# Expert chunks in ten places split by kind, the last two experts interleaved, the last chunk in four loads, the final norm by banks

### What does this kernel compute?

```python
def moe_ffn(h, w_router, b_router, w_gate_up, b_gate_up, w_down, b_down):
    ...
    for e in range(N_EXPERTS):        # 32 experts, w_gate_up[e] 1024x2048, w_down[e] 1024x1024
        y = clamped_swiglu(hf @ w_gate_up[e] + b_gate_up[e]) @ w_down[e] + b_down[e]
        out = out + combine[:, e:e + 1].astype(hf.dtype) * y

x = x + moe_ffn(rms_norm(x, norm_ffn[l]), ...)
return rms_norm(x, norm_final)
```

### What does the change do?

Ten places instead of eight: eight for gate and up chunks (two experts), two for down chunks (one expert). The two new places lie over memory of the mixers (`chunk8` from `pbuf` on, `chunk9` over `onsa`, `opool`, `omem` and `x_sb`), and the small buffers of the expert loop move elsewhere. Gate and up of expert n+2 are requested when gate and up of n have been multiplied, down of n+1 when down of n has. In the last two experts gate and up of the last are multiplied ahead of both down products of the last but one; the last chunk comes as four loads; the last norm works on banks of 512 columns, with its table of ScalarE loaded earlier.

```diff
+GATE_CHUNKS = 4
+PLACES = 10
...
+        chunk8, chunk9 = sb("chunk8", [P, 4, D], at=top[0]), sb("chunk9", [P, 4, D], at=late_at)
+        chunks = [ring[:, i] for i in (0, 1, 2, 3)] + [ring[:, i] for i in (5, 6, 7)] + [chunk9[:, :, :], ring[:, 4], chunk8[:, :, :]]
...
+        def place_of(n, i):
+            return GATE_CHUNKS * (n % 2) + i if i < GATE_CHUNKS else 2 * GATE_CHUNKS + i - GATE_CHUNKS
...
# SyncE, ahead of the loop
-            for i in range(3, SHARED // 2):
-                load_chunk(sp, 0, i, i)
+            load_chunk(sp, 0, 0, 3)
+            load_chunk(sp, 0, 0, 4)
+            load_chunk(sp, 0, 0, 5)
             for j in range(SHARED // 2, RING):
                 for i in range(2):
                     computed(sp, last_use(*CHUNKS[len(CHUNKS) - RAW + 2 * j - SHARED + i]))
-                load_chunk(sp, j // EXPERT_CHUNKS, j % EXPERT_CHUNKS, j)
+                load_chunk(sp, 1, 1, j - SHARED // 2)
+            sp.wait_ge(s_xadd, 1)
+            load_chunk(sp, 1, 1, 3)
...
# SyncE, in the loop
-            def load_next(n, j):
-                e = n + (j + RING) // EXPERT_CHUNKS
-                sp.wait_ge(e_mul, n * EXPERT_CHUNKS + (j + 1))
-                load_chunk(sp, e if isinstance(e, int) else e % NE, (j + RING) % EXPERT_CHUNKS, j % RING)
+            def load_next(n, q, ahead):
+                for i in range(GATE_CHUNKS if ahead else 0):
+                    sp.wait_ge(e_mul, n * EXPERT_CHUNKS + (i + 1))
+                    load_chunk(sp, expert_of(n + 2), q + 2, i)
+                for i in range(GATE_CHUNKS, EXPERT_CHUNKS):
+                    sp.wait_ge(e_mul, n * EXPERT_CHUNKS + (i + 1))
+                    load_chunk(sp, expert_of(n + 1), q + 1, i)
...
# SyncE, the down chunks of the last expert
+            n = more_rounds * NE + (NE - 2)
+            for i in range(2):
+                sp.wait_ge(e_mul, n * EXPERT_CHUNKS + (EXPERT_CHUNKS + 2 + i + 1))
+                if i == 0:
+                    load_chunk(sp, (n + 1) % NE, UNROLL - 1, GATE_CHUNKS)
+                else:
+                    src = chunk_source((n + 1) % NE, GATE_CHUNKS + 1)
+                    for r in range(4):
+                        sp.dma_start(chunks[PLACES - 1][:, r, :], src[:, D * r:D * (r + 1)]).then_inc(part_landed[r], 16)
...
# TensorE, the last two experts
+            def last_two(n):
+                par = UNROLL - 1
+                gate_up(n - 1, par - 1, lambda i: chunk_landed(pe, n - 1, par - 1, i))
+                gather(n)
+                turn_weights(n - 1, par - 1)
+                pe.wait_ge(e_y, n)
+                scatter(1, 0)
+                turn_rows(n - 1, True)
+                scatter(1, 1)
+                turn_tokens(n)
+                gate_up(n, par, lambda i: chunk_landed(pe, n, par, i))
+                pe.wait_ge(e_at, n)
+                w = chunk_landed(pe, n - 1, par - 1, 4)
+                for r in range(4):
+                    m = halves(Y_BANK, aT[:, r, 0, :], w[:, r, :], r == 0)
+                m.then_inc(e_mul, 1)
+                turn_weights(n, par)
+                turn_rows(n, False)
+                w = chunk_landed(pe, n - 1, par - 1, 5)
+                for r in range(4):
+                    m = halves(Y_BANK, aT[:, r, 1, :], w[:, r, :], False)
+                m.then_inc(e_mul, 1)
...
+                w = chunk_landed(pe, n, par, 4)
+                for r in range(4):
+                    m = halves(Y_BANK, aT_last[:, r, 0, :], w[:, r, :], r == 0)
+                m.then_inc(e_mul, 1)
+                for r in range(4):
+                    pe.wait_ge(part_landed[r], 16)
+                    m = halves(Y_BANK, aT_last[:, r, 1, :], chunks[PLACES - 1][:, r, :], False)
...
# VectorE, the last norm
-                variance(12, 9 + t, 5 + t, (t, t + 1))
-                dve.scalar_tensor_tensor(y_out(t), ps[:, 2 * t:2 * t + 2, :].rearrange("p b n -> p (b n)"), stat[:, 12 + t:13 + t],
-                                         gfin[:, :], ALU.mult, ALU.mult).then_inc(s_fin, 1)
+            def weigh_rows(b):
+                dve.wait_ge(s_ss, 9 + b)
+                at = slice(512 * (b % 2), 512 * (b % 2) + 512)
+                dve.tensor_tensor(y_out(b // 2)[:, at], ps[:, b, :], gfin[:, at], ALU.mult).then_inc(s_yg, 1)
...
+            dve.tensor_scalar(y_out(1), y_out(1), stat[:, 13:14], None, ALU.mult).then_inc(s_fin[1], 1)
```

More of the change, by code:

```diff
@@ L123 @@
 GATE_BANK, UP_BANK, TOKEN_BANK, Y_BANK = 4, 5, 6, 7
-assert len(CHUNKS) % RAW == 0 and UNROLL * EXPERT_CHUNKS % RING == 0 and NE % UNROLL == 0
+assert len(CHUNKS) % RAW == 0 and UNROLL % 2 == 0 and NE % UNROLL == 0
 def job_order():
@@ L302, in build @@
         selb = sb("selb", [P, NT, NE], BF16)
+        eq_at = top[0]
         eq4 = sb("eq4", [P, NT, TOPK, NE])
@@ L337, in build @@
         raw_landed = [sem(f"raw_landed{i}") for i in range(RAW)]
-        ring_landed = [sem(f"ring_landed{i}") for i in range(RING)]
+        ring_landed = [sem(f"chunk_landed{i}") for i in range(PLACES)]
+        s_xadd = sem("x_added")
         s_ident, s_const, s_cst1 = sem("in_ident"), sem("in_const"), sem("in_const_rope")
@@ L357, in build @@
         s_init = sem("expert_memory_zeroed")
-        s_fin, s_out = sem("final_rows"), sem("out_stored")
+        s_fin, s_out = [sem(f"final_rows{t}") for t in range(NT)], sem("out_stored")
         s_sum, s_cnt = sem("squares_added"), sem("counted")
@@ L366, in build @@
         e_y, e_sc = sem("y_copied"), sem("scattered")
+        part_landed = [sem(f"last_chunk_landed{i}") for i in range(4)]
+        s_last, s_yg = sem("last_block_scattered"), sem("rows_weighted")
         def place(name):
@@ L415, in build, with chunk_source, load_chunk @@
         out_d = out[0].rearrange("(t p) d -> p t d", p=P)
[L417 to L420 removed]
+        def place_of(n, i):
+            return GATE_CHUNKS * (n % 2) + i if i < GATE_CHUNKS else 2 * GATE_CHUNKS + i - GATE_CHUNKS
+        def chunk_source(e, i):
+            src, k = (w_gu, i) if i < GATE_CHUNKS else (w_dn, i - GATE_CHUNKS)
             src = src[e] if isinstance(e, int) else src[bass.ds(e, 1)].rearrange("a p k n -> (a p) k n")
[L422 to L425 removed]
+            return src[:, k, :]
+        def load_chunk(eng, e, par, i):
+            c = place_of(par, i)
+            return eng.dma_start(chunks[c].rearrange("p k n -> p (k n)"), chunk_source(e, i)).then_inc(ring_landed[c], 16)
         def chunk_landed(eng, n, par, i):
[L429 to L433, removed]
+            c = place_of(par, i)
+            if i < GATE_CHUNKS:
+                eng.wait_ge(ring_landed[c], n * 8 + (16 * (par // 2 + 1) - 8 * par))
+            else:
+                eng.wait_ge(ring_landed[c], n * 16 + 16)
+            return chunks[c]
         def y_out(t):
@@ L519, in _ @@
             with sp.Fori(0, more_rounds * (NE // UNROLL) + (NE // UNROLL - 1)) as i:
[L520 to L523, removed]
+                for q in range(UNROLL):
+                    load_next(i * UNROLL + q, q, True)
+            for q in range(UNROLL - 2):
+                load_next(more_rounds * NE + (NE - UNROLL + q), q, True)
+            n = more_rounds * NE + (NE - 2)
[3 more added lines that the diff above has]
+                    load_chunk(sp, (n + 1) % NE, UNROLL - 1, GATE_CHUNKS)
+                else:
+                    src = chunk_source((n + 1) % NE, GATE_CHUNKS + 1)
+                    for r in range(4):
+                        sp.dma_start(chunks[PLACES - 1][:, r, :], src[:, D * r:D * (r + 1)]).then_inc(part_landed[r], 16)
             for t in range(NT):
-                sp.wait_ge(s_fin, t + 1)
+                sp.wait_ge(s_fin[t], 1)
                 sp.dma_start(out_d[:, t, :], y_out(t)).then_inc(s_out, 16)
@@ L814, in part_logits @@
                     k = 4 * half + c
-                    m = pe.matmul(o[NE * c:NE * (c + 1), 0:P], wrt[:, k, :], accT[:, t, k, :],
+                    m = pe.matmul(o[NE * c:NE * (c + 1), 0:P], wrt[:, k, :], accT[:, half, c, :],
                                   start=(half == 0), stop=(half == 1), skip_group_check=True, tile_position=(0, NE * c))
@@ L888, in scatter, with gate_up @@
                 m.then_inc(e_sc, 1)
-            def expert(n, par, last):
+            def gate_up(n, par, landed):
                 pe.wait_ge(e_bs, n + 1)
@@ L897, in expert @@
                 for i in range(4):
-                    w = chunk_landed(pe, n, par, i)
+                    w = landed(i)
                     for r in range(2):
@@ L903, in expert, with turn_weights @@
                     m.then_inc(e_mul, 1)
-                if not last:
-                    gather(n + 1)
+            def turn_weights(n, par):
                 pe.wait_ge(e_g, n + 1)
@@ L910, in expert, with turn_rows @@
                 m.then_inc(e_gt, 1)
-                pe.wait_ge(e_y, n + 1)
-                scatter(n - 1, 1 - par % 2, 0)
+            def turn_rows(n, gathered):
                 pe.wait_ge(e_act, n + 1)
-                if not last:
```

(136 more changed lines are left out.)

51 lines of the change are left out of this document (31 added, 20 removed).

### What did one profiled run look like?

How to read it: one execution, slowest core, us unless ns; L and a number is a source line. 1 busy time by engine, 2 the same in 40 slices (tenths; PEclk the granted TensorE clock), 3 DMA queues, 4 the chain that set the end, 5 groups by cost and what they waited for, 6 DMA issues and landing times.

```text
span 1186.8 us, 13533 instructions
## 1 busy us (share of the span) xinstructions
PE 1124.8 (95%) x5463; PEld 492.9 (42%) x5463; DVE 261.5 (22%) x541; ACT 177.2 (15%) x386; POOL 24.5 (2%) x47
## 2 busy tenths in 40 slices
PE   8999999989999999999999999999999999999996
PEld 5988778633333333333333333333333333333331
DVE  1435664351111112111111111111111111111112
ACT  2422332021111111111111111111111111111112
POOL 0430000000000000000000000000000000000000
PEclk9999999999999999999999999999999999999999
DMA  9653524768999999999999999999999999999994
GB/s 314 242 172 144 213 72 142 274 240 337 431 431 430 432 431 431 432 431 431 431 430 433 431 431 432 431 431 432 431 432 431 431 433 431 431 430 431 431 430 206
DMA packets 51763, 440.85 MB, mean 371 GB/s; under 512 B 9862, under 2 KB 11192, under 8 KB 27160
## 3 DMA queue, kind: packets, MB, share of 16 engines
q1 hardware_dynamic: 50836, 438.94, 88.6%
q0 software_dynamic: 528, 0.92, 0.3%
q10 hardware_dynamic: 372, 0.62, 0.2%
HBM read 439.02 MB, written 1.05 MB: 371 GB/s over the span
## 4 chain that ended last, share of the span: by engine, by line
PE 62%; DMA 29%; DVE 6%; ACT 2%; issue 1%; DVEq 0%; SPq 0%; ACTq 0%
PE ps L865 37%; DMA ring<-in_w_gate_up 29%; PE ps L538 9%; PE ps L780 2%; PE ps L796 2%; DVE a_sb L1420 2%; PE ps L886 2%; DVE g_sb L1416 1%; DVE g_sb L1412 1%; PE ps L917 1%; PE ps L586 1%; ACT s_sb L1112 1%; PE ps L879 1%; PE ps L712 1%; PE ps L603 1%
## 5 line engine op out<-in xcount | busy, mean ns | idle before, releaser
L865 PE MATMUL ps<-ring,xe 128*64 128x512 f32 x2048 | 455.7, 597 | 32.1 <-DMA ring<-in_w_gate_up 32.1
L865 PEld LDWEIGHTS ps<-ring,xe 128*64 128x64 f32 x2048 | 144.8, 137 | 325.1 <-issue 249.6
L865 PE MATMUL ps<-ring,aT 128*64 128x512 f32 x1024 | 226.8, 595 | 0.0
L1412 DVE TENSOR_SCALAR g_sb<-ps 128x512 f32<-128x512 f32 x32 | 22.1, 692 | 759.4 <-PE ps L865 759.4
L865 PEld LDWEIGHTS ps<-ring,aT 128*64 128x64 f32 x1024 | 70.7, 137 | 133.9 <-issue 133.1
L538 PE MATMUL ps<-bufB,raw 128*128 128x256 f32 x512 | 112.8, 379 | 0.0
L538 PEld LDWEIGHTS ps<-bufB,raw 128*128 128x128 f32 x512 | 96.3, 190 | 12.6
L1112 ACT ACTIVATE s_sb<-g_sb 128x512 f32<-128x512 f32 x32 | 20.1, 629 | 506.1 <-DVE g_sb L1412 506.1
L886 PE MATMUL ps<-y_sb,scat 64*128 64x512 f32 x264 | 74.2, 640 | 0.7 <-ACT y_sb L1122 0.7
L865 PE MATMUL ps<-bufB,onehot 128*64 128x512 f32 x256 | 60.4, 592 | 0.1
L1122 ACT ACTIVATE y_sb<-ps 128x512 f32<-128x512 f32 x32 | 19.1, 597 | 206.8 <-PE ps L865 206.8
(11 more groups left out here) (226 smaller groups left out, 592.3 us busy)
## 6 DMA issues: line engine op xcount, KB each, us to landing
ring<-in_w_gate_up SPq DMA_DIRECT2D x128, 2048.0 KB, 30.5
ring<-in_w_down SPq DMA_DIRECT2D x64, 2048.0 KB, 35.0
raw<-in_w_in SPq DMA_DIRECT2D x18, 1024.0 KB, 7.2
raw<-in_w_out SPq DMA_DIRECT2D x4, 1024.0 KB, 4.8
raw<-in_w_mem_kv SPq DMA_DIRECT2D x2, 1024.0 KB, 6.5
raw<-in_w_up_nsa SPq DMA_DIRECT2D x4, 512.0 KB, 6.3
raw<-in_w_in SPq DMA_DIRECT2D x2, 560.0 KB, 11.8
x_sb<-in_x SPq DMA_DIRECT2D x2, 512.0 KB, 4.1
```

Source lines behind the costliest of these rows:

```text
L865: m = pe.matmul(ps[SLOTS * h:SLOTS * (h + 1), bank, :], lhs, rhs[:, 512 * h:512 * (h + 1)], start=start, stop=True, skip_group_check=True)
L1412: dve.tensor_scalar(g_sb[:, :], ps[:, GATE_BANK, :], LIMIT, None, ALU.min).then_inc(e_g, 1)
```

### How fast was the old version?

| What | Value |
|---|---|
| time, median of 3 | 1188.8 us |
| profiled execution, its own time | 1189.76 us |
| its span | 1186.8 us |
| PE busy over the span | 1124.8 us (95%) |
| DMA, mean over the span | 371 GB/s |
| loads of expert chunks | 192 of 2 MB |
| PE waits for expert chunks (gate and up) | 32.1 us in 37 waits |
| PE starts on the first expert chunk | 267.3 us |
| `ACT_TABLE_LOAD` after the last down product | 1177.33 us, 1.28 us long |
| last VectorE operation starts, takes | 1182.50 us, 1.28 us |

### Did it help?

About level: a run takes 0.31% more time than it did.

The changed kernel takes 1193.55 us (median of 7 runs, 1191.12 to 1194.96) and the kernel before, on the same chip, 1189.11 us (7 runs, 1188.8 to 1190.83): ratio 1.0031, 95% interval 1.002 to 1.0042. The change makes the kernel slower by about 0.3%, 4.4 us. The profiled execution took 1192.23 us with a span of 1190.1 us, against 1189.76 and 1186.8 us before.

A forecast was written before the change was run, and what follows sets the result against it. The prediction took DMA, full at 430 GB/s, to bound the expert loop at 29.2 us an expert against TensorE's 27.0. A head gain of 9.7 us and a tail loss of 10.5 gave +0.8, so 1189.5 us, range 1186.5 to 1192.0.

The forecast's parts named there:

- DMA is the limit of the loop, and two more chunks fit into its idle time ahead of the loop, worth 9.7 us: Head: about 10 us of DMA idle before the loop takes two chunks, putting everything behind them 9.7 us earlier.
- From the wait for down of the expert before the last two: Tail: wait ends at 1121.9 us; TensorE then works until 1164 us, when the last down product's first half is requested.
- the forecast's 1125.4: Tail: end of the half down product (3.5 us) that TensorE needs after the wait ending at 1121.9 us.
- The last load takes 7.6 us and lands at 1176.5: End: second half of the last down product, requested at 1168.5 us, lands at 1176.5; last quarter multiplied by 1177.5.
- DMA runs dry for over 10 us, which takes the gain back: Tail: late requests leave DMA empty for over 10 us; loss of 10.5 us in the sum against 9.7 gained.
- 42 us from the wait to the first late request: Tail: TensorE's work from 1121.9 to 1164 us: 3.5, 20.0, a 0.5 wait for copied tokens, 14.5 and 3.5 us.
- The norm by banks is even: Last norm: saves about the table load's overhang, but has four squares and an extra pass; counted as even.
- Sum +0.8 us, within 0.2%: Whole kernel: -9.7 + 10.5 = +0.8 us, giving 1189.5 us; chance of same 0.70.
- the forecast's upper end: Whole kernel: slower, at 1192 us, if the tenth chunk isn't in before the loop starts; chance of slower 0.13.

The follow-up runs named there:

- the fastest kernel: Changed kernel with the ten places as one ring in order of use, unrolled by ten, and the old order of the last two experts: 1185.62 us, ratio 0.996.
- the three kernels unrolled by ten: Changed kernel unrolled by ten, without further rounds: places split by kind 1196.31 us; places in order of use 1190.89 us; the latter with the plain end 1185.62 us.

### Why was the prediction right or wrong?

The kernel was forecast at 0.8 us over the kernel before and took 4.4 us more. The main cause of the measured 4.4 us: the two more places do bring the stream of chunks 9.9 us ahead, but splitting the places by kind spends that lead on loading gate and up of an expert ahead of down of the expert before it, which TensorE needs first. TensorE keeps step with the down chunks, which come last, and is left with too much work behind its last wait: even with no wait for a chunk at all the last two experts take 52.3 us, and the lead never becomes an earlier end. With the places in the order of use, at equal unrolling, the kernel took 1190.89 us instead of 1196.31 (of which early requests of the last two chunks alone are 1.4 to 2.4 us). With the old order of the last two experts it took 1193.35 us with the places split by kind, and 1185.62 us with the places in the order of use, the latter in spite of an unrolling that costs 2 to 3 us, and faster than the 1189.39 us that the kernel before took on the same chip.

Point by point:

- **DMA is the limit of the loop, and two more chunks fit into its idle time ahead of the loop, worth 9.7 us.** Right for the stream, though from 1063.2 us on TensorE was the limit: 317 GB/s against 205 from 260 to 280 us, and 190 chunks had moved by 1149.2 us instead of 1159.1.
- **From the wait for down of the expert before the last two (predicted: 1121.9 us) TensorE needs until 1164 us, and only then is the last down product's first half requested.** The request came at 1164.5. That the time agreed so well is luck, for TensorE did not wait there: its last wait in the loop ended at 1063.2 us. Ahead of the last four experts stands the product of the down biases (L1040, 3.63 us), which the forecast left out, and right behind it the granted clock fell to half: 14.37 us of gate and up products took 16.01. This is the busy time by stretch of the changed kernel:

```profile
1069.00:1070.00 1.00, 1.00 (x4) 0.37 (x2) 0.00 (x0) 0.00 (x0) 0.00 (x0) 1.00 1.02 426
1070.00:1071.00 1.00, 1.00 (x6) 0.33 (x6) 0.00 (x0) 0.00 (x0) 0.00 (x0) 0.86 0.96 410
1071.00:1072.00 1.00, 1.00 (x6) 0.32 (x4) 0.00 (x0) 0.00 (x0) 0.00 (x0) 0.50 1.04 442
...
1074.00:1075.00 1.00, 1.00 (x6) 0.28 (x4) 0.00 (x0) 0.00 (x0) 0.00 (x0) 0.94 0.99 426
```

  From then on TensorE ran without a wait at 27.0 us an expert, and ended that down product at 1126.3 us, 0.9 us later than the forecast's 1125.4. The eight products and the half clock (3.6 and 1.6 us) had just used up the 4.4 us by which TensorE is faster than DMA over two experts (27.0 against 29.2 us each). The kernel before has the same product and a longer stretch at half clock (0.50 from 1064 to 1070 us), and lost nothing by them, since its TensorE waited for chunks afterwards, up to 1160.8 us.
- **The last load takes 7.6 us and lands at 1176.5.** This is the step that failed: the last chunk was requested at 1168.9 us, and its last quarter landed at 1179.1, 10.2 us later. (The forecast's own sum, 1168.5 + 7.6, is 1176.1 and not 1176.5.) The 7.6 us was the least that any load of the kernel before had needed, and the forecast took each of the two late loads as if it were alone. The last quarter is issued 1.65 us after the first and took 8.55 us, and with the chunk as one load of 2 MB again it took 8.6 us behind the other late load, while the kernel took 1196.09 us. The end of the last load was forecast 2.6 us too early, which is the gap between a span of 1187.6 us (0.8 more than before) and the measured 1190.1. The Trainium skill, "DMA: Bandwidth & Descriptors", section "Anatomy of one DMA — SWDGE (gpsimd) path", gives a fit of about 2.0 us plus the bytes at 436 GB/s, made on the software path; an estimate from it is 6.8 us for 2 MB. The traces have 7.6 us at the least, 7.7 us for the first of the two late loads and 8.6 us behind it, and they decide.
- **DMA runs dry for over 10 us, which takes the gain back.** The dry time is there (1 GB/s from 1150 to 1165 us), but as a cause it was mis-stated: with the two chunks requested at 1131.7 and 1135.1 us, so that DMA wasn't short at all, the kernel took 1191.17 us, 2.4 us less by the medians and 1.4 us by the ratios to the kernel before. What takes the gain back is the work that TensorE has left. The sum of the forecast had that in it (42 us from the wait to the first late request), the sentence had not.
- **The norm by banks is even.** Right: 10.1 us from the last down product to the end before, 9.9 after. The table load of ScalarE is out of the way, four squares of half the width take its place.
- **Sum +0.8 us, within 0.2%.** The span grew by 3.3 us and the median by 4.4, to 1193.55 us, which is 1.6 us above the 1192.0 of the forecast's upper end. The last 1.1 us is the spread of executions: the changed kernel's range over 3.8 us, the kernel before over 2.0, and the profiled execution is the second shortest of the changed kernel's seven (spans from 1189.0 to 1191.8 us, median 1191.4). A stretch at half clock that the old kernel absorbs and the changed one can't would do that; the trace of the kernel with the last down chunks requested early has a mean clock of 0.66 in 1070:1080 where the changed kernel has 0.83, and is 1.6 us later after it. Over the seven executions of the changed kernel the shortest span has the highest mean clock (1189.0 us at 0.998) and the longest one of the lowest (1191.8 us at 0.996), while the kernel before is as short at 0.995 as at 0.998 (1186.5 and 1186.3 us at the least). That this explains the spread of the medians was argued, not shown.

Where the 9.9 us went, then. The last down product should have ended 9.9 us earlier and ended 3.5 us later (1180.2 against 1176.7), a gap of 13.4 us. At equal unrolling the places in the order of use, with the last two chunks requested early, give back 5.4 us, and the old order of the last two experts another 5.3 us, 10.7 us together. Late requests alone are 1.4 to 2.4 us, which the 5.4 already hold. The interleaved end paid nowhere: it was worth nothing with the places split by kind and cost 5.3 us with them in order. Each is a difference of medians of 4 to 10 runs with intervals of 0.1 to 0.2%, so the split of the 13.4 us is rough, and the fastest kernel still got only 4.6 us of the lead (905.1 us from the first expert product to the end of the last down product, against 909.7 before).

### What carries over to other kernels?

Where DMA was the limit here, two more buffers paid only with the stream in the order in which its data are used. Read two numbers: how far the stream is ahead, and how much work is left behind the last wait for it. A lead spent on data that is needed later is lost at the end.

A wait of SyncE for a place to be free is part of the end's chain once the queue is empty, and a load issued into an empty queue cost 7.6 to 7.7 us here, and 8.6 us right behind another such load, not its 4.87 us in the stream. Hold an interleaving of the last steps against the order in which their data come; the same edit was worth 0 us in one order of loads and cost 5.3 us in the other.

### What did the runs show of the hardware?

- TensorE's granted clock fell to half, 1.2 of 2.4 GHz, in both kernels just behind eight products of 32 partitions (1066.9 to 1070.5 us in the changed kernel, 1060.5 to 1064 before), while TensorE was busy without a gap. It stayed there for about 3.4 us in the changed kernel and 6.8 us in the kernel before. Those products alone don't bring it about: in the three kernels unrolled by ten the same eight products run at 821 to 839 us, and the clock stayed at 1.00 behind them. In one of these, with the places split by kind, it fell to 0.50 from 712 to 714 us, after TensorE had stood 2.2 us for a down chunk.
- The 16 DMA engines seem not to end together. In the fastest kernel their mean share was about half for nearly 6 us at the end, and its last gate and up chunk landed at 1157.8 us, 3.0 us ahead of the kernel before, with two more chunks loaded ahead of the loop. The Trainium skill, "DMA: Bandwidth & Descriptors", section "Why a DMA increments its semaphore by 16 and not by 1", says that the engines of one DMA finish independently and that only the full count means that all has landed; the stretches of that kernel agree with it, 0.62 down to 0.38 from 1160 to 1166 us with the last chunks still out.
- Unrolling the loop by ten instead of four fetched 0.46 MB more of instructions and cost 2 to 3 us (1196.31 us against 1193.55). In a kernel so unrolled TensorE also stood for 1.93 and 3.32 us, released by nothing that the profile shows, where the loop turned (538 and 542 us).
